# The trunk stage of a hybrid decoder layer: branch order, where inputs are split, and who issues the last stores

## The chip, the cores and the metric

The kernel runs on one NeuronCore of one Trainium2 chip. The metric is the device time of one execution in microseconds (us), the median of the runs shown. The engines are named as in the profile: PE (TensorE matmuls), PEld (its weight loads), DVE (VectorE), ACT (ScalarE), POOL (GpSimd) and SP (SyncE); SPq, ACTq and POOLq are the queues on which these engines issue transfers. A granted clock of 1.00 is TensorE at 2.4 GHz, 0.50 at 1.2 GHz.

## What is computed

The reference is one layer of a decoder for a prompt of 1024 tokens and 8 decoded sequences of 8 tokens, T = 1088 columns in all. Three branches (a gated recurrence `o_a`, a state space model with a gated unit `o_b`, sparse attention `o_c`) run on the normalised input; then comes the trunk, which the change is about:

```python
wb = w["w_branch"]
m = jax.nn.sigmoid(ga) * (o_a @ wb[0]) + jax.nn.sigmoid(gb) * (o_b @ wb[1]) + jax.nn.sigmoid(gc) * (o_c @ wb[2])
x = x + m @ w["w_out"]
gate, up = jnp.split(rms_norm(x, w["norm_ffn"]) @ w["w_gate_up"], [D_FF], axis=-1)
x = x + (jax.nn.silu(gate) * up) @ w["w_down"]
```

The width of the model is 1024, of a branch 512, of the feed-forward part 2816. All is float32.

## The kernel before

The stages run one behind another: projections, recurrence, compression, sample attention, prompt attention (`prompt_attention_stage`) and trunk (`trunk_stage`). A stage ends when all engines have met at a barrier. Everything is stored transposed, features on the 128 partitions and the 1088 tokens along the free dimension. Each engine has its own program in program order, and semaphores tie them together; nothing is planned at run time.

**Split products.** A float32 product is three passes in the faster format float32r: ACT copies a tile to its high part (`weights_hi`, L2728, for weights), DVE subtracts to get the low part (`weights_lo`, L2819), and PE adds low x high, high x low and high x high (`products`, L2636). Each pass goes over the 1088 columns in three pieces of 364, 364 and 360, so one contraction tile of 128 costs 9 matmuls.

**Prompt attention's end.** For each of 8 heads POOL waits for DVE's tiles and stores the head's output to `attn_rows` (L1900); at its end POOL waits for all stores to land, and then the barrier can be met. SP has by then loaded the gated unit's inputs ahead.

**Trunk, start.** PE transposes the state space model's rows (L2651) through PSUM and DVE copies them (L2836); then for 4 chunks PE multiplies with the gated unit's weights (L2659) and transposes two tiles of attention rows (L2643), ACT takes the sigmoid (L2733) and DVE the product (L2823). Inputs of the merge are high and low parts of the three branches, `br_hi` and `br_lo`: branch 0 (recurrence) in chunks 0:4, branch 1 (gated unit) in 4:8, branch 2 (attention) in 8:12, whose sample columns come by a transfer of their own. ACT splits branch 1 at L2751 and the sample columns of branch 2 at L2753; DVE's counterparts are L2832 and L2850.

**MERGE** makes 8 chunks of 128 features, in pairs over two weight slots `s`. A chunk is three branch products of 4 contraction tiles, in branch order 0, 1, 2, alternately into two sets of three PSUM banks. DVE multiplies each by its sigmoid (L2862), which frees the set (`set_free`), and adds them into `merged` (L2865, L2867). The sigmoids stand in `side(s)`, which lies in the same buffer as the later `in_hi`.

**OUT** has 8 units of 8 contraction tiles on `in_hi` and `in_lo`, the split of `merged` (ACT L2768, DVE L2877). They are made when all of `merged` is there, ACT's behind the split of both first weight slots. DVE adds each unit to x (L2887; x comes by one transfer, L2583), ACT squares it (L2775), DVE sums the squares (L2893), POOL stores it (L2616).

**UP** has 2 x 11 pairs of units (gate and linear part) and **DOWN** 2 x 8 units. UP's inputs are the split of x times the gain, into the same `in_hi` and `in_lo` (ACT L2787, DVE L2907), made when the last OUT unit has ended. Behind UP's first unit PE adds the squares over the partitions (L2703, a product with ones, into the set of banks 3 to 5), DVE adds epsilon (L2912), ACT takes the root (L2790) and DVE the reciprocal (L2916). Only then can DVE scale UP's results (L2928); ACT takes Silu (L2797) and only behind it splits the next weights.

**Weights** stream: SP loads a slot (L2559) when PE has ended the unit that read it, ACT and DVE split it. The low part lies in the slot itself.

**End.** DVE adds DOWN's units (L2958) and POOL stores them to `y_t` (L2622), the last of all included.

## Time and profile before

| | us |
|---|---|
| median of 3 runs | 3038.42 (3037.74 to 3042.3) |
| span of the profiled execution, first to last instruction | 3030.0 |
| PE busy | 2789.8 (92%) |
| PEld busy | 2559.6 (84%) |
| DVE busy | 1292.4 (43%) |
| ACT busy | 836.5 (28%) |
| POOL busy | 413.6 (14%) |
| mean granted TensorE clock | 0.953 |

The span leaves out what lies before the first and behind the last instruction, so it is shorter than the time of a run. Busy times overlap between engines. The chain of waits follows the work back from the last instruction to whatever released it. In the list of groups the matmuls of L2636 (all of MERGE, OUT, UP and DOWN) are the largest of PE. The profile gives a stretch's granted clock beside its busy time.

### The profile page before, as it was taken

What the parts mean: (1) busy time and instruction counts of PE and PEld (TensorE: products, weight loads), DVE (VectorE), ACT (ScalarE), POOL (GpSimd) and SP (SyncE); (2) the same over time, 40 slices, a digit from 0 to 9 for tenths busy, and PEclk for the clock granted to TensorE, in tenths of its full rate; (3) what the DMA queues carried; (4) which work ended last, traced back from release to release, by engine and by line L of the source; (5) the groups of instructions that cost most, each with busy time, mean ns of one, the idle gap of its engine ahead of it and who ended that gap; (6) DMA issues with size and microseconds to landing.
All of it is one profiled execution on the core that took longest, in us unless ns stands there. A gap on an engine that the chain in (4) does not pass through costs nothing. (4 is left out here: it accounts for less than half of the span.)

```text
span 3030.0 us, 46684 instructions
## 1 busy us (share of the span) xinstructions
PE 2789.8 (92%) x17082; PEld 2559.6 (84%) x17082; DVE 1292.4 (43%) x3010; ACT 836.5 (28%) x1559; POOL 413.6 (14%) x560
## 2 busy tenths in 40 slices
PE   6999998999997898878949999899999999999998
PEld 5888998988987666664638888699989999999998
DVE  7555412443443576324526666445343331233321
ACT  4221111012111344333526656422132220011110
POOL 2121000222221433227710000000000000000000
PEclk8999999999998899988969999999999999999999
DMA  3222223123232676568640112333211113211132
GB/s 130 89 82 68 67 87 127 70 97 109 82 112 64 205 209 200 151 172 229 197 102 26 50 50 73 128 116 144 94 50 42 48 49 110 91 42 42 42 106 87
DMA packets 194206, 305.99 MB, mean 101 GB/s; under 512 B 41423, under 2 KB 147086, under 8 KB 191942
## 3 DMA queue, kind: packets, MB, share of 16 engines
q1 hardware_dynamic: 155394, 221.13, 23.3%
q0 software_dynamic: 20400, 63.59, 6.0%
q10 hardware_dynamic: 18260, 19.36, 2.0%
q8 instruction: 81, 1.33, 0.2%
q14 instruction: 71, 0.58, 0.1%
HBM read 238.73 MB, written 78.24 MB: 105 GB/s over the span
## 5 line engine op out<-in xcount | busy, mean ns | idle before, releaser
L2636 PE MATMUL tr_ps<-tr_act_in_r,tr_w_hi 128*128 128x364 f32 (+1 forms) x2496 | 488.0, 331 | 0.0
L2636 PEld LDWEIGHTS tr_ps<-tr_act_in_r,tr_w_hi 128*128 128x128 f32 x2496 | 429.6, 190 | 0.0
L2636 PE MATMUL tr_ps<-tr_wide_r,tr_w_hi 128*128 128x364 f32 (+1 forms) x1632 | 315.8, 329 | 0.0
L2636 PE MATMUL tr_ps<-tr_act_in_r,tr_w_r 128*128 128x364 f32 (+1 forms) x1248 | 278.6, 332 | 14.0 <-DVE tr_act_in_r L2877 6.9
L2636 PEld LDWEIGHTS tr_ps<-tr_wide_r,tr_w_hi 128*128 128x128 f32 x1632 | 277.4, 188 | 0.0
L2636 PEld LDWEIGHTS tr_ps<-tr_act_in_r,tr_w_r 128*128 128x128 f32 x1248 | 219.7, 190 | 15.4 <-issue 15.4
L63 PE MATMUL hg_ps<-tokens_hi,gw_lo 128*128 128x364 f32 (+1 forms) x576 | 197.3, 343 | 21.3 <-ACT hg_g_stage L2267 8.8
L64 PE MATMUL hg_ps<-tokens_r,gw_hi 128*128 128x364 f32 (+1 forms) x576 | 193.0, 335 | 0.0
L65 PE MATMUL hg_ps<-tokens_hi,gw_hi 128*128 128x364 f32 (+1 forms) x576 | 192.9, 335 | 0.0
L2636 PE MATMUL tr_ps<-tr_wide_r,tr_w_r 128*128 128x364 f32 (+1 forms) x816 | 180.1, 329 | 3.3 <-DVE tr_wide_r L2832 3.3
L2728 ACT ACTIVATE tr_w_hi<-tr_w 128x1024 fp32r<-128x1024 f32 (+2 forms) x76 | 88.6, 1166 | 311.8 <-DMA tr_w<-w_down_in 184.7
L2819 DVE TENSOR_TENSOR tr_w_r<-tr_w,tr_w_hi 128x1024 fp32r<-128x1024 f32 (+2 forms) x76 | 103.6, 1364 | 152.9 <-ACT tr_w_hi L2728 152.8
L63 PE MATMUL np_ps<-wt_hi,tokens_r 128*128 128x388 f32 (+1 forms) x432 | 150.6, 349 | 15.8 <-DVE tokens_r L599 15.8
L1301 DVE TENSOR_TENSOR cc_raw_lo<-cc_ps,cc_raw_hi 128x256 fp32r<-128x256 f32 x264 | 98.5, 417 | 144.3 <-ACT cc_raw_hi L1110 144.3
L63 PE MATMUL cc_ps<-cc_raw_hi,cw_w_lo 128*128 128x512 f32 (+1 forms) x288 | 127.1, 441 | 26.9 <-DVE cc_raw_lo L1301 26.9
L1422 POOL DMA_DIRECT2D sa_v_pages<-cache_in x256 | 137.1, 536 | 89.4 <-issue 78.2
L64 PE MATMUL np_ps<-np_wt_r,tokens_hi 128*128 128x388 f32 (+1 forms) x432 | 147.3, 341 | 0.0
L65 PE MATMUL np_ps<-wt_hi,tokens_hi 128*128 128x388 f32 (+1 forms) x432 | 147.1, 340 | 0.0
L2636 PEld LDWEIGHTS tr_ps<-tr_wide_r,tr_w_r 128*128 128x128 f32 x816 | 141.3, 188 | 3.6 <-DVE tr_wide_r L2832 3.6
L1110 ACT ACTIVATE cc_raw_hi<-cc_ps 128x256 fp32r<-128x256 f32 x264 | 87.4, 384 | 194.2 <-PE cc_ps L1145 194.1
L63 PEld LDWEIGHTS hg_ps<-tokens_hi,gw_lo 128*128 128x128 f32 x576 | 111.5, 194 | 26.3 <-ACT hg_g_stage L2267 14.5
L1029 POOL COPY cc_paired<-cc_pages 128x512 f32<-128x512 f32 x132 | 86.5, 671 | 220.5 <-PE cc_ps L1145 123.7
(513 smaller groups left out, 5215.5 us busy)
## 6 DMA issues: line engine op xcount, KB each, us to landing
cc_pages<-cache_in SPq DMA_DIRECT2D x256, 128.0 KB, 3.1
tr_w<-w_gate_up_in SPq DMA_DIRECT2D x44, 512.0 KB, 3.4
sa_v_pages<-cache_in POOLq DMA_DIRECT2D x256, 64.0 KB, 2.6
proj_feat<-hg_g_stage POOLq DMA_DIRECT2D x24, 544.0 KB, 3.8
tr_act_in<-proj_feat SPq DMA_DIRECT2D x24, 544.0 KB, 5.2
gw<-w_gates_in SPq DMA_DIRECT2D x24, 512.0 KB, 4.0
sa_k_pages<-cache_in SPq DMA_DIRECT2D x192, 64.0 KB, 2.8
tr_w<-w_down_in SPq DMA_DIRECT2D x16, 704.0 KB, 4.0
```

What stands on the lines that cost most here:

```text
L63: pe.matmul(out, w_lo, x_hi, start=first, stop=False)
L64: pe.matmul(out, w_hi, x_lo, start=False, stop=False)
L65: return pe.matmul(out, w_hi, x_hi, start=False, stop=last)
L1029: pool.tensor_copy(paired[:, u], pages[:, u % SLOTS].rearrange("p t (s d) -> p s t d", d=HD)).then_inc(paired_set, 1)
L1110: last = act.activation(raw_hi[:, i % 2, g, :, 32 * m:32 * m + 32].rearrange("p j (u c) -> p u j c", u=2), ps[:, at % 4, :].rearrange("p ( ...
L1301: last = dve.tensor_tensor(dst, ps[:, at % 4, :].rearrange("p (u g c j) -> p u g j c", u=2, g=2, c=16)[:, :, g], hi, ALU.subtract)
L1422: pool.dma_start(v_pages[:, p % 2, h, 4 * n + a], cache[ids[a]][:, 384:512]).then_inc(v_in[p % 2], 16)
L2636: last = pe.matmul(ps[:, 3 * bs + c, 0:z - a], wp, xp[:, k, a:z], start=(k == 0 and n == 0), stop=(k == len(tiles) - 1 and n == 2))
L2728: act.activation(w_hi[:, s, 0:n], w[:, s, 0:n], ACT.Copy).then_inc(w_hi_set, 1)
L2819: dve.tensor_tensor(w_lo[:, s, 0:n], w[:, s, 0:n], w_hi[:, s, 0:n], ALU.subtract).then_inc(w_split, 1)
```

## The change

Five places change.

1. The store of attention's last head moves from POOL to SP, and the wait for its landing (`last_rows`) from the end of the attention stage to the head of SP's trunk program, ahead of its first load.
2. MERGE takes the branches in the order 0, 2, 1; ACT and DVE split the sample columns of branch 2 ahead of branch 1.
3. In the last MERGE chunk ACT and DVE split merged rows in between: rows 0 and 1 when the second last pair is merged, rows 2 to 4 behind the seventh chunk, rows 5 to 7 behind the eighth. `in_hi` gets another order of rows (`HI_ROW`); rows 6 and 7 of its buffer hold no sigmoids. The split of OUT's second weight slot comes last.
4. UP's inputs 0 to 6 are split under the last OUT unit, each when PE tells (`in_used`) that it has used the tile; the last OUT addition on DVE comes behind them. The variance matmul moves from behind UP's first unit to ahead of that unit's last contraction tile and into banks 3, 7 and 6, of which DVE frees bank 3 first. For UP's first pair ACT and DVE split the next weights ahead of Silu and of the scaling.
5. The last two stores of `y_t` move from POOL to SP.

The diff, cut to what this text speaks of:

```diff
 prompt_attention_stage, sync:
             ahead.load(sp, *ahead_in)
+            sp.wait_ge(S["tile_set"], NT * NH)
+            sp.dma_start(out_rows[:, (NH - 1) * HD:].rearrange("(n p) d -> p n d", p=P), out[:, (NH - 1) % 2]).then_inc(ahead.last_rows, 16)
 gpsimd:
-            for h in range(NH):
+            for h in range(NH - 1):
...
 trunk_stage:
-        in_lo, in_hi = act_in_r[:, 0], act_in_r[:, 1]
+        in_lo = act_in_r[:, 0]
+        HI_ROW = (6, 7, 0, 1, 2, 3, 4, 5)
+        in_hi = [act_in_r[:, 1, r] for r in HI_ROW]
+        ORDER = (0, 2, 1)
+        VAR_BANKS = (3, 7, 6)
...
 sync:
+            sp.wait_ge(glu.last_rows, 16)
             sp.dma_start(rows, c_rows.rearrange("(n p) c -> p n c", p=P)).then_inc(rows_in, 16)
...
+            for s in range(2):
+                sp.wait_ge(added, 3 * KD - 1 + s)
+                sp.dma_start(y_t[(KD - 2 + s) * P:(KD - 1 + s) * P, :], resid[:, s]).then_inc(y_last, 16)
+            sp.wait_ge(y_last, 32)
 gpsimd:
-                with pool.Fori(0, KD // 2) as i:
+                with pool.Fori(0, KD // 2 - h) as i:
 tensor, products:
+                    if used and k < len(tiles) - 1:
+                        last.then_inc(used, 1)
 MERGE:
-                    for b in range(3):
-                        pe.wait_ge(br_split, b + 1)
-                        bs = (3 * s + b) % 2
+                    for j, b in enumerate(ORDER):
+                        pe.wait_ge(br_split, j + 1)
+                        bs = (3 * s + j) % 2
...
 OUT:
-            with pe.Fori(1, pairs) as i:
+            with pe.Fori(1, pairs - 1) as i:
                 for s in range(2):
                     out_unit(i, s)
+            out_unit(pairs - 1, 0)
+            out_unit(pairs - 1, 1, None, in_used)
 UP:
-                    up_unit(0, 0, lambda k: pe.wait_ge(in_split, KD + k + 1))
-                    pe.wait_ge(ones_set, 1)
-                    pe.wait_ge(summed, KD + 2)
-                    pe.wait_ge(set_free[1], SETS_UP + 1)
-                    for c, (a, z) in enumerate(THIRDS):
-                        last = pe.matmul(ps[:, 3 + c, 0:z - a], ones[:], ssq[:, a:z], start=True, stop=True)
-                    last.then_inc(var_mm, 1)
+                    def square_sums(k):
+                        pe.wait_ge(in_split, KD + k + 1)
+                        if k == KD - 1:
+                            pe.wait_ge(ones_set, 1)
+                            pe.wait_ge(summed, KD + 2)
+                            pe.wait_ge(set_free[1], SETS_UP + 1)
+                            for bank, (a, z) in zip(VAR_BANKS, COLS[::-1]):
+                                last = pe.matmul(ps[:, bank, 0:z - a], ones[:], ssq[:, a:z], start=True, stop=True)
+                            last.then_inc(var_mm, 1)
+                    up_unit(0, 0, square_sums)
 scalar:
+            act.wait_ge(c_in, 16)
+            act.activation(br_hi[:, 8:12, TP:T], branch[:, 8:12, TP:T], ACT.Copy).then_inc(br_hi_set, 1)
             act.wait_ge(glu_set, NK)
             act.activation(br_hi[:, 4:8], branch[:, 4:8], ACT.Copy).then_inc(br_hi_set, 1)
-            act.wait_ge(c_in, 16)
-            act.activation(br_hi[:, 8:12, TP:T], branch[:, 8:12, TP:T], ACT.Copy).then_inc(br_hi_set, 1)
...
-            for s in range(2):
-                weights_hi(0, OUT[0], s, KD)
-            act.wait_ge(merged_set, KD + 2)
-            for k in range(KD):
-                act.activation(in_hi[:, k], merged[:, k], ACT.Copy).then_inc(in_hi_set, 1)
+            for k in range(2):
+                act.wait_ge(merged_set, k + 3)
+                act.activation(in_hi[k], merged[:, k], ACT.Copy).then_inc(in_hi_set, 1)
+            weights_hi(0, OUT[0], 0, KD)
+            for k in range(2, KD):
+                act.wait_ge(merged_set, KD + 1 + (k >= 5))
+                act.activation(in_hi[k], merged[:, k], ACT.Copy).then_inc(in_hi_set, 1)
+            weights_hi(0, OUT[0], 1, KD)
...
-            act.wait_ge(mm, 2 * KD + 2)
             for k in range(KD):
-                if k == KD - 1:
+                if k < KD - 1:
+                    act.wait_ge(in_used, k + 1)
+                else:
+                    act.wait_ge(mm, 2 * KD + 2)
                     act.wait_ge(added, KD)
-                act.activation(in_hi[:, k], wide[:, k], ACT.Copy, scale=gain[:, k:k + 1]).then_inc(in_hi_set, 1)
+                act.activation(in_hi[k], wide[:, k], ACT.Copy, scale=gain[:, k:k + 1]).then_inc(in_hi_set, 1)
...
 vector:
+            merge_chunk(pairs - 1, 0, next_tiles[MERGE])
+            merged_lo(0, 2)
+            dve.wait_ge(sig, KD)
+            take_product(pairs - 1, 1, 0)
+            merged_lo(2, 4)
+            take_product(pairs - 1, 1, 1)
+            merged_lo(4, 5)
+            take_product(pairs - 1, 1, 2)
+            merge(pairs - 1, 1)
+            merged_lo(5, KD)
+            weights_lo(pairs - 1, u0 + 2, 1, next_tiles[MERGE])
...
             add_out(pairs - 1, 0)
             sum_squares(pairs - 1, 0)
+            dve.wait_ge(const_in, 16)
+            for k in range(KD - 1):
+                scaled_lo(k)
             add_out(pairs - 1, 1)
+            scaled_lo(KD - 1)
             sum_squares(pairs - 1, 1)
...
-            for banks, row in bank_parts(1, rstd):
-                dve.tensor_scalar(row, banks, 1.0 / D, EPS, ALU.mult, ALU.add)
+            for bank, (a, z) in zip(VAR_BANKS, COLS[::-1]):
+                last = dve.tensor_scalar(rstd[:, a:z], ps[:, bank, 0:z - a], 1.0 / D, EPS, ALU.mult, ALU.add)
+                if bank == VAR_BANKS[0]:
+                    last.then_inc(set_free[1], 1)
             dve.drain().then_inc(var_set, 1)
-            dve.sem_inc(set_free[1], 1)
...
-                def up_chunk(i, n_next):
+                def up_chunk(i, n_next, weights_first=False):
+                    if weights_first:
+                        weights_lo(i, u0 + 2, 0, n_next)
                     dve.drain()
                     dve.wait_ge(mm, i * 2 + (u0 + 3))
                     scaled(0, gated)
                     dve.drain().then_inc(g_set, 1)
-                    weights_lo(i, u0 + 2, 0, n_next)
+                    if not weights_first:
+                        weights_lo(i, u0 + 2, 0, n_next)
...
+                if h == 0:
+                    up_chunk(0, n, True)
+                with dve.Fori(1 - h, pairs - 1) as i:
                     up_chunk(i, n)
```

## Rows read from the trace of the kernel before

**Rows 1.** The chain of waits, trunk stage: start us, us, what.

```profile
1971.62 138.28 PE tr_ps L2636 x828
...
2109.97 3.16 DMA tr_w<-w_out_in
...
2116.82 98.03 PE tr_ps L2636 x576
...
2218.01 13.81 PE tr_ps L2636 x72
2231.82 1.84 PE tr_ps L2703 x6
...
2249.84 771.43 PE tr_ps L2636 x4608
```

**Rows 2.** Timeline at attention's end (start us, us, [idle before]); DMA issue.

```profile
1913.78 0.28 DVE L2106 SCALAR_TENSOR_TENSOR pa_out<-pa_ps,pa_cols,pa_out 128x64 f32<-128x64 f32 x1
1914.35 0.89 POOL L1900 DMA_DIRECT2D attn_rows<-pa_out  x1 [38.89 <-DVE pa_out L2106]
1919.33 7.79 PE L2651 MATMUL tr_ps<-tr_ident,tr_act_in 128*128 128x128 f32 x36 [6.31 <-PEq L97]
...
attn_rows<-pa_out POOLq DMA_DIRECT2D x1, 256.0 KB, 3.2
```

**Rows 3.** Stretches, PE: from:to, us, busy (count), granted clock, DMA share, GB/s.

```profile
1919.30:1921.00 1.70, 1.67 (x8) 0.50 0.57 61
...
2219.70:2222.50 2.80, 2.80 (x11) 0.51 0.02 6
```

**Rows 4.** Stretch of all engines; the clock comes third last.

```profile
2250.00:3022.00 772.00, 771.26 (x4608) 770.96 (x4608) 210.14 (x218) 121.77 (x109) 7.99 (x15) 1.00 0.19 65
```

**Rows 5.** Timeline where MERGE begins.

```profile
1962.99 3.85 ACT L2751 ACTIVATE tr_wide_r<-tr_wide 128x4352 fp32r<-128x4352 f32 x1
...
1971.62 0.77 PE L2636 MATMUL tr_ps<-tr_wide_r,tr_w_r 128*128 128x364 f32 x3 [3.28 <-DVE tr_wide_r L2832]
```

**Rows 6.** Timeline from MERGE to OUT; load of x (KB, us to landing).

```profile
2103.92 1.35 DVE L2862 TENSOR_TENSOR tr_act_in<-tr_act_in,tr_ps 128x728 f32<-128x728 f32 x2 [4.58 <-PE tr_ps L2636]
...
2112.72 1.29 DVE L2867 TENSOR_TENSOR tr_act_in<-tr_act_in 128x1088 f32<-128x1088 f32 x1
...
2114.12 8.10 ACT L2768 ACTIVATE tr_act_in_r<-tr_act_in 128x1088 fp32r<-128x1088 f32 x8
...
2115.38 9.70 DVE L2877 TENSOR_TENSOR tr_act_in_r<-tr_act_in,tr_act_in_r 128x1088 fp32r<-128x1088 f32 x8
...
2116.82 1.25 PE L2636 MATMUL tr_ps<-tr_act_in_r,tr_w_r 128*128 128x364 f32 x3 [6.94 <-DVE tr_act_in_r L2877]
...
tr_wide<-x_t_in SPq DMA_DIRECT2D x1, 4352.0 KB, 13.9
```

**Rows 7.** Timeline from OUT to UP, DVE.

```profile
2207.31 1.23 DVE L2819 TENSOR_TENSOR tr_w_r<-tr_w,tr_w_hi 128x1024 fp32r<-128x1024 f32 x1 [0.55 <-ACT tr_w_hi L2728]
...
2216.51 10.19 DVE L2907 SCALAR_TENSOR_TENSOR tr_act_in_r<-tr_wide,tr_gain,tr_act_in_r 128x1088 fp32r<-128x1088 f32 x8 [0.29 <-issue]
```

**Rows 8.** Timeline of UP's first pair.

```profile
2235.31 0.74 PE L2636 MATMUL tr_ps<-tr_act_in_r,tr_w_r 128*128 128x364 f32 x3 [1.67 <-DVEq L2914]
...
2243.59 1.35 DVE L2928 TENSOR_TENSOR tr_wide<-tr_ps,tr_rstd 128x728 f32<-128x728 f32 x2 [0.39 <-issue]
...
2249.84 1.27 PE L2636 MATMUL tr_ps<-tr_act_in_r,tr_w_r 128*128 128x364 f32 x3 [2.24 <-DVE tr_w_r L2819]
```

**Rows 9.** Chain at the end; DMA issues (count, KB, us to landing).

```profile
3022.28 0.49 DVEq L2960
...
3023.45 0.52 POOL y_t_out L2622
...
proj_feat<-hg_g_stage POOLq DMA_DIRECT2D x24, 544.0 KB, 3.8
...
hgrn_t<-hg_o ACTq DMA_DIRECT2D x4, 544.0 KB, 2.7
```

More of the change, by code:

```diff
@@ L1794, in __init__ @@
         self.loaded = new_sem("glu_loaded")
+        self.last_rows = new_sem("last_rows")
     def load(self, engine, rows_in, w_in, ident_in):
@@ L1901, in _ @@
             for x in range(2):
-                pool.wait_ge(out_stored[x], 16 * (NH // 2))
+                pool.wait_ge(out_stored[x], 16 * len(range(x, NH - 1, 2)))
         @block.tensor
@@ L2633, in products @@
                     wh, wl = w_hi[:, ws, wk], w_lo[:, ws, wk]
-                    for n, (wp, xp) in enumerate(((wl, hi), (wh, lo), (wh, hi))):
+                    for n, (wp, xp) in enumerate(((wl, hi[k]), (wh, lo[:, k]), (wh, hi[k]))):
                         for c, (a, z) in enumerate(THIRDS):
-                            last = pe.matmul(ps[:, 3 * bs + c, 0:z - a], wp, xp[:, k, a:z], start=(k == 0 and n == 0), stop=(k == len(tiles) - 1 and n == 2))
+                            last = pe.matmul(ps[:, 3 * bs + c, 0:z - a], wp, xp[:, a:z], start=(k == 0 and n == 0), stop=(k == len(tiles) - 1 and n == 2))
+                    if used and k < len(tiles) - 1:
+                        last.then_inc(used, 1)
                 return last
@@ L2714, in down_unit @@
                     pe.wait_ge(set_free[s], i + (set_use(s, h) + KH + 1))
-                    products(s, s, range(n), hid_hi, hid_lo, at_tile).then_inc(mm, 1)
+                    products(s, s, range(n), [hid_hi[:, k] for k in range(n)], hid_lo, at_tile).then_inc(mm, 1)
                 down_unit(0, 0, lambda k: pe.wait_ge(hid_split, h * KH + k + 2))
@@ L2847, in _, with take_product, merge @@
                     weights_lo(0, 0, 1, 12)
-            branch_lo(1)
-            dve.wait_ge(br_hi_set, 3)
+            dve.wait_ge(br_hi_set, 2)
             dve.tensor_tensor(br_lo[:, 8:12, TP:T], branch[:, 8:12, TP:T], br_hi[:, 8:12, TP:T], ALU.subtract)
             dve.drain().then_inc(br_split, 1)
+            branch_lo(1)
             u0, pairs, n = MERGE
-            def merge_chunk(i, s, n_next):
-                dve.wait_ge(sig, i * 2 + (s + 1))
-                for b in range(3):
-                    bs = (3 * s + b) % 2
-                    dve.wait_ge(br_mm, i * 6 + (3 * s + b + 7))
-                    for banks, row in bank_parts(bs, side(s)[:, b]):
-                        last = dve.tensor_tensor(row, row, banks, ALU.mult)
-                    last.then_inc(set_free[bs], 1)
+            def take_product(i, s, j):
+                b, bs = ORDER[j], (3 * s + j) % 2
+                dve.wait_ge(br_mm, i * 6 + (3 * s + j + 7))
+                for banks, row in bank_parts(bs, side(s)[:, b]):
+                    last = dve.tensor_tensor(row, row, banks, ALU.mult)
+                last.then_inc(set_free[bs], 1)
+            def merge(i, s):
                 dve.drain()
@@ L2867, in merge_chunk, with merged_lo @@
                 dve.tensor_tensor(flat(merged[:, bass.ds(i * 2 + s, 1)]), side(s)[:, 0], side(s)[:, 2], ALU.add).then_inc(merged_set, 1)
+            def merge_chunk(i, s, n_next):
+                dve.wait_ge(sig, i * 2 + (s + 1))
+                for j in range(3):
+                    take_product(i, s, j)
+                merge(i, s)
                 weights_lo(i, u0 + 2, s, n_next)
+            def merged_lo(first, last):
+                for k in range(first, last):
+                    dve.wait_ge(in_hi_set, k + 1)
+                    dve.tensor_tensor(in_lo[:, k], merged[:, k], in_hi[k], ALU.subtract).then_inc(in_split, 1)
             with dve.Fori(0, pairs - 1) as i:
@@ L2872, in _ @@
                     merge_chunk(i, s, n)
-            for s in range(2):
-                merge_chunk(pairs - 1, s, next_tiles[MERGE])
-            for k in range(KD):
-                dve.wait_ge(in_hi_set, k + 1)
-                dve.tensor_tensor(in_lo[:, k], merged[:, k], in_hi[:, k], ALU.subtract).then_inc(in_split, 1)
+            merge_chunk(pairs - 1, 0, next_tiles[MERGE])
[9 more added lines that the diff above has]
+            weights_lo(pairs - 1, u0 + 2, 1, next_tiles[MERGE])
             u0, pairs, n = OUT
```

36 lines of the change are left out of this document (20 added, 16 removed).

## The prediction

> **What bounds the kernel now.** I read the engine table first, then the chain of waits in order of time, then the timeline around each break of that chain. TensorE is busy for most of the span, so the question is where it stops. In the trunk stage the chain is TensorE work but for five breaks [rows 1]: the start of the stage, the second branch, the first unit of OUT, the first unit of UP with the variance behind it, and the store that ends the kernel. The diff touches these five places and none besides. What a break costs is its idle time plus the slow restart behind it. The unit of measure is 138.28 / 828 = 0.167 us a matmul [rows 1]; 36 matmuls (a branch product) take 6.0 us, 72 (an OUT or UP unit) 12.0 us, one contraction tile of 9 takes 1.5 us. Against it 576 matmuls of OUT took 98.03 - 96.2 = 1.8 us too long, the first UP unit 13.81 - 12.0 = 1.8, and the 4608 after the variance 771.43 - 769.5 = 1.9 [rows 1]; each came behind an idle PE, and in one of them the granted clock was 0.51 [rows 3], the 1.2 GHz level. The 828 matmuls behind 3.28 us of idle show no such loss [rows 1, 5].
>
> **Part 1, start of the stage.** The last attention result is written by DVE at 1913.78 + 0.28 = 1914.06; Pool's store starts at 1914.35 and lands 3.2 us later, at 1917.55; PE starts the trunk at 1919.33, 1.78 us behind the landing [rows 2]. After the change SP issues that store and the wait for it stands at the head of SP's trunk queue, so the barrier waits for the issue alone. No SP issue of this shape is in the trace; its price lies between 0 and Pool's own 0.89 [rows 2]; I take 0.5, so the trunk starts at 1914.06 + 0.5 + 1.78 = 1916.35 and gains 3.0 (2.5 to 3.5). The new wait holds back SP's whole trunk queue (attention rows, hgrn_t, weights, c_t, gain, gates): they start at about 1917.4 instead of 1919.3, earlier too, by 1 us less than PE. The first use of these loads on PE is the transposes behind the first GLU chunk, over 10 us into the stage, so this costs nothing; with no cover it would cost that 1 us. A second effect: the transposes at the start run at a clock of 0.50 [rows 3], behind 6.31 us of idle [rows 2]. The idle becomes 3.3 us. Behind 3.28 us PE went on at full rate [rows 5], behind 3.16 (2214.85 to 2218.01) it fell [rows 1, 3]. The gain is between 0 and half of the 7.79 us that the 36 transposes took [rows 2]; as DVE copies pace them I take 0.5.
> The Trainium skill (TensorE: Matmul & The Clock Gate, section on the HAM clock gate) says that the throttled state is the default and activity releases it; the two idle times of about 3.2 us show both outcomes. By the rule alone this second gain is 0, and the sum 0.5 smaller.
>
> **Part 2, branches as 0, 2, 1.** Branch 1 (GLU) is split last: ACT takes 3.85 us from 1962.99, then DVE, and PE stood 3.28 us until 1971.62 for it [rows 5], from 1968.3 on. Branch 2 lacks only the sample columns, 256 elements a partition instead of 4352, so 3.85 / 17 = 0.23 us and a fixed start, an estimate of 0.4 each on ACT and DVE. ACT now does it at 1963, so it is ready near 1965, before PE ends branch 0. PE then runs branch 2 to 1974.3. The GLU split moves 0.4 later, to about 1972; DVE's product of branch 0, 1.35 us [rows 6], frees the banks for the third product at 1973.4. Gain 3.3, with 0.9 to spare (0 to 3.3).
>
> **Part 3, MERGE to OUT.** PE stood 6.94 us [rows 6] because the last merge ended at 2112.72 + 1.29 = 2114.0, ACT had a weight split ahead of the merged rows, and DVE one ahead of the first low part [rows 6]. After the change rows 0 to 4 are split under the last merge chunk. DVE is idle 4.58 us before each product [rows 6]; it fits two splits of 1.21 (9.70 / 8) into the first gap, two into the next, one into the third. The first two delay the end of chunk 7's first product from 2103.92 - 4.58 = 2099.3 to 2101.7; PE wants its banks at 2103.9, so 2.2 us cover it; without cover the price is these 2.4 us. PE starts OUT at 2109.9 and takes 7.5 us over rows 0 to 4, to 2117.4. Rows 5 to 7 follow the merge at 2114.0: ACT 1.0 each (8.10 / 8), DVE 1.2 each, so ready at 2116.4, 2117.6, 2118.8, each ahead of PE. The second unit's weights, moved behind them, are split by 2120.1; PE needs them at 2121.9. Next late: x_t, issued right behind OUT's second weight load (2109.97 [rows 1]) as before, 13.9 us to landing [rows 6], so about 2124.3. The first addition, 1.35, waits for it after a memset, then square, sum and weight split, all of 1.1 to 1.3 us: about 2131.4, wanted by PE at 2134. Sharing the DMA engines with the next weight load (512 KB, 3.16 us alone [rows 1]) takes up to 1.7 of these 2.6. Gain 6.9 + 1.8 = 8.7 (5 to 8.7).
>
> **Part 4, OUT to UP and the variance.** The input splits of UP begin under the last OUT unit, tile by tile as PE signals. DVE is the slower: 10.19 / 8 = 1.27 each, from the weight split's end at 2207.31 + 1.23 = 2208.5 [rows 7]: seven end at 2217.5, the first at 2209.8, long before PE wants it at 2214.85. Then the last addition (1.35, as a product, and a drain) to 2219.3, row 7's split to 2221.7, square and sum to 2223.5. PE reaches tile 7 at 2214.85 + 10.5 = 2225.4, so the variance matmul, 1.84 us [rows 1], starts unhindered. The wait for in_used on ACT has no one behind it who is late, and the last x1 store, 3 us later, is wanted only at 2237. The second UP unit starts 1.5 us behind the variance; of its banks only one is shared, and DVE frees it after 64 columns. Then the tightest place: from the end of the variance matmul, at 2231.82 + 1.84 = 2233.66, to the end of the scaling of the first UP result, at 2243.59 + 1.35 [rows 8], were 11.3 us. After the change the weight split (1.23 [rows 7], with its waits 1.4) and a third small instruction (0.2) join it: 12.9. PE has 1.5 + 12.0 = 13.5 us of work beside it. It fits with 0.6 us. The weight split, for which PE stood 2.24 us [rows 8], then no longer waits behind Silu. Gain: idle 3.2 (2214.85 to 2218.01 [rows 1]), 1.7 and 2.2 [rows 8], restarts 1.8 + 1.9, together 10.8 (7 to 11).
>
> **Part 5, the end.** DVE's last drain ended at 3022.28 + 0.49 = 3022.77, Pool's store started at 3023.45 [rows 9]. SP had OUT's second weight load going 0.07 us behind PE's end (1971.62 + 138.28 = 2109.90 to 2109.97 [rows 1]), so SP starts 0.6 earlier. A 544 KB store lands in 2.7 us from ACT's queue and 3.8 from Pool's [rows 9]; SP's own store of this size is not in the trace. Bounds 0.6 and 1.7; I take 1.2, the middle.
> The Trainium skill (DMA: Bandwidth & Descriptors, Specifications) gives a first byte after about 1 us on the gpsimd path and 0.6 on the sync path; by it the end would gain 0.6 + 0.4 = 1.0 and the sum fall by 0.2.
>
> **The sum.** 3.0 + 0.5 + 3.3 + 8.7 + 10.8 + 1.2 = 27.5 us against the profiled span of 3030.0, so 3002.5. The median of the runs lies 3038.42 - 3030.0 = 8.4 above that span; it is what stands around the span, which the change leaves alone. Forecast 3010.9, 0.9% faster.
>
> **The rivals.** *A new wait in UP.* If the chain of Part 4 is 1 to 2 us longer than I made it, PE stands before the second pair of UP for 1 or 2 us and restarts slowly: 1.5 + 1.9 = 3.4 back, 3014.3. For it: 0.6 us to spare on a sum of ten steps. Late x_t (Part 3) or late banks in Part 2 have the same size; two of the three together give 3018. *The barrier still waits for the store.* Then Part 1 does not do what it says: 3010.9 + 3.5 = 3014.4; the trace has no stage end without such a wait to compare with, so nothing excludes it. *The gains are given back and more, slower than before.* PE would run from 1962 to the end without a break. Should the granted clock of the long UP and DOWN stretch fall under such a load, 771 us at a clock below 771 / (771 + 27.5) = 0.966 eat all of it; at 0.95 the stretch takes 771 / 0.95 - 771 = 40.6 us longer, and the time is 3010.9 + 40.6 = 3051.5. Against it: 772 us at a granted clock of 1.00 in one piece [rows 4]. *Half a fall*, a clock of 0.97 to 0.975, would cost some 22 us and leave it within 0.2%: about 3033.
>
> **How the numbers follow.** Forecast as it stands, within 2.5 us: 0.57. One or two of the small waits, or the barrier: 0.35, at 3014 to 3018. No difference that can be told: 0.05. Slower: 0.03. The range goes from 3008.0 (Part 1's clock and the upper ends of Parts 1 and 5, together some 3 us) to 3018.5 (two small waits). A difference of 0.2%, 6 us, is about what a measurement of this kernel can tell from none; so faster 0.92, same 0.05, slower 0.03.
>
> **What would show it.** In the profile after: PE's first trunk transpose under 3 us behind DVE's last attention result; no idle PE at the second branch, the first OUT unit, the first two UP units, and a granted clock of 1.00 over each; the chain of waits one piece of TensorE from the first merge product to the last DOWN unit; the last store on SP's queue. The prediction is wrong if PE waits for w_split or set_free in the second pair of UP, for added in OUT, or if the trunk still starts 5 us behind attention.

## The result, and the profile after

The changed kernel takes 3008.18 us, the median of four runs (3000.61 to 3012.8), against 3038.08 for the four of the kernel before beside them: a ratio of 0.990 (95%: 0.9883 to 0.9917), 29.9 us less. Timed again later it took 3005.15 (five runs; ratio 0.9897, 0.9877 to 0.9917). The forecast was 3010.9 with a range from 3008.0 to 3018.5: the first median stands 0.2 us above the range's lower end, the second 2.9 below it.

Single runs lie up to 19 us apart (before: 3028.78 to 3047.49; changed: 3000.61 to 3012.8), so I compare stretches inside the profiled executions. From the end of DVE's last attention result to the end of the span the kernel before takes 3030.0 - 1914.06 = 1115.94 us and the changed one 3011.3 - 1925.35 = 1085.95: **29.99 us less, all of it from attention's end on**. The 27.5 us forecast fall short by 2.5.

The chain of waits of the changed kernel, trunk stage (start us, us, what), answers [rows 1]. Line numbers have moved: L2650 is now `products`, L2723 the variance matmul.

```profile
1926.75 4.90 PE tr_ps L2667 x20
...
1969.49 250.92 PE tr_ps L2650 x1503
2220.41 1.94 PE tr_ps L2723 x6
2222.35 783.21 PE tr_ps L2650 x4689
```

From the first product of the merge to the last of DOWN nothing but TensorE is on the chain, at 250.92 / 1503 = 0.167 us a matmul. The breaks of [rows 1, 5, 6, 8] inside the stage are gone, and those at its two ends are shorter. PE to PE, the merge and OUT (1440 matmuls) went from 252.77 us (1962.08 to 2214.85) to 240.4, which is 12.4 less, and the rest up to the last DOWN unit from 806.42 to 795.67, 10.75 less.

The start of the stage in the changed kernel's timeline (start us, us, [idle before]) answers [rows 2]:

```profile
1925.07 0.28 DVE L2109 SCALAR_TENSOR_TENSOR pa_out<-pa_ps,pa_cols,pa_out 128x64 f32<-128x64 f32 x1
1925.38 0.37 SPq L1892 DMA_DIRECT2D attn_rows<-pa_out  x1
1926.75 7.58 PE L2667 MATMUL tr_ps<-tr_ident,tr_act_in 128*128 128x128 f32 x36 [2.44 <-PEq L97]
```

PE starts 1.40 us behind DVE's end; before it was 5.27. That is 3.87 us where I had 3.0. At the end of the kernel, PE's last matmul to the end of the span went from 8.73 us (3021.27 to 3030.0) to 5.74 (3005.56 to 3011.3), 2.99 where I had 1.2. SP's last store, which answers [rows 9]:

```profile
3007.08 0.35 SPq L2620 DMA_DIRECT2D y_t_out<-tr_wide  x1
```

What I missed at both ends shows in the list of the instructions that close a stage (the line of its `with`). The kernel before, attention (L1810) and trunk (L2493); columns are engine, operation, count, ns min/median/max, first and last start:

```profile
L1810 DVEq DRAIN  x1: 292/292/292, 1913.8 to 1913.8; - x1
L1810 POOLq DRAIN  x1: 707/707/707, 1917.8 to 1917.8; - x1
...
L2493 SPq DRAIN  x1: 7/7/7, 2994.7 to 2994.7; - x1
L2493 POOLq DRAIN  x1: 2012/2012/2012, 3026.6 to 3026.6; - x1
```

And the changed kernel:

```profile
L1811 POOLq DRAIN  x1: 625/625/625, 1882.3 to 1882.3; - x1
L1811 SPq DRAIN  x1: 123/123/123, 1925.8 to 1925.8; - x1
...
L2496 POOLq DRAIN  x1: 1849/1849/1849, 2978.4 to 2978.4; - x1
L2496 SPq DRAIN  x1: 7/7/7, 3010.0 to 3010.0; - x1
```

A queue closes its part of a stage with a drain. Pool's took 0.7 and 2.0 us, stood behind Pool's last wait, and everything else waited for it. With the last store and wait on SP, Pool's drains run 43 and 32 us earlier, beside other work, and SP's own are short. In the prediction the first was hidden in "1.78 us behind the landing", which I carried over as the price of the barrier; the second had no term at all.

### The profile page after: what moved, and what is told of

Its sections match the earlier page's. It is cut to its first block and busy times, and to the rows that moved or that the text cites. A ratio compares the mean times of both kernels' runs of the same rounds, so it can differ in the third digit from the quotient of the medians.

```text
span 3011.3 us, 46655 instructions
## 1 busy us (share of the span) xinstructions
PE 2798.2 (93%) x17082; PEld 2566.3 (85%) x17082; DVE 1296.3 (43%) x3011; ACT 826.9 (27%) x1550; POOL 412.9 (14%) x557
## 5 line engine op out<-in xcount | busy, mean ns | idle before, releaser
L2650 PE MATMUL tr_ps<-tr_act_in_r,tr_w_hi 128*128 128x364 f32 (+1 forms) x2496 | 485.1, 330 | 0.0
L2650 PEld LDWEIGHTS tr_ps<-tr_act_in_r,tr_w_hi 128*128 128x128 f32 x2496 | 426.9, 189 | 0.0
L2650 PE MATMUL tr_ps<-tr_wide_r,tr_w_hi 128*128 128x364 f32 (+1 forms) x1632 | 316.0, 329 | 0.0
L2650 PEld LDWEIGHTS tr_ps<-tr_wide_r,tr_w_hi 128*128 128x128 f32 x1632 | 277.6, 188 | 0.0
L2650 PE MATMUL tr_ps<-tr_act_in_r,tr_w_r 128*128 128x364 f32 (+1 forms) x1248 | 276.8, 330 | 0.0
L2650 PEld LDWEIGHTS tr_ps<-tr_act_in_r,tr_w_r 128*128 128x128 f32 x1248 | 218.2, 189 | 0.5 <-issue 0.5
L2650 PE MATMUL tr_ps<-tr_wide_r,tr_w_r 128*128 128x364 f32 (+1 forms) x816 | 180.1, 329 | 0.0
L2650 PEld LDWEIGHTS tr_ps<-tr_wide_r,tr_w_r 128*128 128x128 f32 x816 | 141.6, 188 | 0.1
```

Source lines behind the costliest of these rows:

```text
L2650: last = pe.matmul(ps[:, 3 * bs + c, 0:z - a], wp, xp[:, a:z], start=(k == 0 and n == 0), stop=(k == len(tiles) - 1 and n == 2))
```

## The experiments

Each undoes one piece of the change, or adds one, and is measured inside its trace: by the interval at a stage end, or by PE's stretch from the first merge product to the variance matmul (250.92 us after the change) or to the last DOWN unit (1036.07). Those that undo a piece ran once each. That is enough for prices of some tenths, as the pieces that an experiment leaves alone repeat: the 1503 matmuls took 250.92 or 250.95 us and the 4689 behind the variance 783.21 or 783.25 in every trace whose chain shows them whole. "Theory" and "rival" are what was expected before the run.

**The four at the stage ends.** e_store_pool takes Part 1 back; Pool's loop stores all eight heads again:

```
-            sp.wait_ge(S["tile_set"], NT * NH)
-            sp.dma_start(out_rows[:, (NH - 1) * HD:].rearrange("(n p) d -> p n d", p=P), out[:, (NH - 1) % 2]).then_inc(ahead.last_rows, 16)
...
-            for h in range(NH - 1):
+            for h in range(NH):
```

> Part 1 alone undone: the last head's store is issued and waited for by Pool inside the attention stage again. Measured from the end of DVE's last attention result to PE's first trunk transpose (5.27 us in the kernel before, 1.40 after the change) and from that same DVE end to the end of the span (1085.95 after the change). Theory (landing wait plus Pool's drain behind it, 0.7 us, both were on the path): 5.2 to 5.3 us, the stretch 1089.9, and a drain of about 0.7 us on Pool directly behind its wait. The prediction as it stood (landing and issue only, 3.0 us): 4.4 us, 1089.0. Rival (the gain at this place came from the shorter last head or another accident of the execution, not from the moved store): 1.4 us, 1086.

Its timeline at the end of attention, and its drain there:

```profile
1916.40 0.28 DVE L2106 SCALAR_TENSOR_TENSOR pa_out<-pa_ps,pa_cols,pa_out 128x64 f32<-128x64 f32 x1
1916.98 0.89 POOL L1900 DMA_DIRECT2D attn_rows<-pa_out  x1 [38.90 <-DVE pa_out L2106]
...
1921.96 1.30 PE L2663 MATMUL tr_ps<-tr_ident,tr_act_in 128*128 128x128 f32 x5 [6.31 <-PEq L97]
```

```profile
L1810 POOLq DRAIN  x1: 707/707/707, 1920.4 to 1920.4; - x1
```

Measured 1921.96 - 1916.68 = 5.28 us, the stretch 1090.1 and the drain back in its place, as the theory had it. e_store_spwait leaves the store on SP and moves only the wait back, from the head of SP's trunk queue to the end of its attention queue:

```
             sp.dma_start(out_rows[:, (NH - 1) * HD:].rearrange("(n p) d -> p n d", p=P), out[:, (NH - 1) % 2]).then_inc(ahead.last_rows, 16)
+            sp.wait_ge(ahead.last_rows, 16)
...
-            sp.wait_ge(glu.last_rows, 16)
```

> Only the place of the wait is undone: SP issues the last head's store, but waits for its landing inside the attention stage, so the barrier waits for the transfer as it did before the change; Pool's queue ends early. Same measure as in e_store_pool (1.40 us after the change, 5.27 before). Theory (of the 3.9 us about 2.6 are the landing and the rest Pool's later start and its drain, which SP does not have): 3.9 to 4.1 us. Rival A (the landing is all of it, drains cost nothing): 5.2. Rival B (the queue is all of it, the landing costs nothing): 1.4.

Its timeline there:

```profile
1926.11 0.28 DVE L2110 SCALAR_TENSOR_TENSOR pa_out<-pa_ps,pa_cols,pa_out 128x64 f32<-128x64 f32 x1
...
1930.00 1.30 PE L2667 MATMUL tr_ps<-tr_ident,tr_act_in 128*128 128x128 f32 x5 [4.64 <-PEq L97]
```

Measured 1930.00 - 1926.39 = 3.61 us, a little under the theory's 3.9 and far from both rivals. So of the 3.87 us the landing is 3.61 - 1.40 = 2.2, and Pool's later start, slower landing and longer drain are the other 1.7. e_end_pool takes Part 5 back:

```
-                sp.wait_ge(added, 3 * KD - 1 + s)
-                sp.dma_start(y_t[(KD - 2 + s) * P:(KD - 1 + s) * P, :], resid[:, s]).then_inc(y_last, 16)
-            sp.wait_ge(y_last, 32)
...
-                with pool.Fori(0, KD // 2 - h) as i:
+                with pool.Fori(0, KD // 2) as i:
```

> Part 5 alone undone: Pool issues and waits for the last two stores again. Measured from PE's last matmul to the end of the span: 8.73 us in the kernel before, 5.74 after the change. Theory (Pool's drain of 2.0 us behind its last landing is on the path, beside a later issue and a slower landing): 8.7 us. The prediction as it stood (issue and landing only, 1.2 us): 6.9. Rival (the end's 3.0 us are scatter between executions): 5.7.

```profile
L2496 POOLq DRAIN  x1: 2012/2012/2012, 2994.4 to 2994.4; - x1
```

Measured 2997.7 - 2989.02 = 8.68 us, as the theory had it, with Pool's drain back at the end. e_end_spwait lets Pool issue the last two stores, but SP still wait for them:

```
-                sp.wait_ge(added, 3 * KD - 1 + s)
-                sp.dma_start(y_t[(KD - 2 + s) * P:(KD - 1 + s) * P, :], resid[:, s]).then_inc(y_last, 16)
             sp.wait_ge(y_last, 32)
...
+                pool.wait_ge(added, 3 * KD - 1 + s)
+                pool.dma_start(y_t[(KD - 2 + s) * P:(KD - 1 + s) * P, :], resid[:, s]).then_inc(y_last, 16)
```

> Pool issues the last two stores, SP waits for their landing on a semaphore of its own, so Pool reaches its drain while the last transfer runs. Same measure as e_end_pool. Theory (the drain is a price of its own at the end of Pool's queue that can run beside the transfer): 6.6 to 6.9 us, about 2 us less than with Pool's own wait. Rival A (the drain cannot end before the transfers that Pool issued have landed, and takes its 2 us behind them): 8.7. Rival B (the gain of Part 5 lies in SP's issue and landing alone): 8.7 also, but with Pool's drain over before the landing.

The queues at the end of its trunk:

```profile
L2496 POOLq DRAIN  x1: 3777/3777/3777, 3003.1 to 3003.1; - x1
L2496 SPq COMPARE_BRANCH  x1: 38/38/38, 3005.8 to 3005.8; - x1
```

Measured 3008.2 - 3001.08 = 7.1 us, 1.6 less than e_end_pool: between the theory and its rivals, nearer the theory. Not all of the 1.6 is the drain's: outside its loop Pool also starts the store 0.4 us earlier, 1.8 us behind PE's last matmul (3002.86) instead of 2.2 (2991.18 in e_end_pool). The other 1.2 is the part of the drain that ran beside the transfer. It began there, but took 3.78 us instead of 2.01 and ended 1.1 us behind the landing that SP saw, so it was hidden in part only. Why it grows isn't settled.

**The breaks of the trunk.** e_order012 restores the order of the branches; ACT and DVE split branch 1 (the gated unit, GLU) ahead of branch 2's sample columns again:

```
-        ORDER = (0, 2, 1)
+        ORDER = (0, 1, 2)
```

> Part 2 alone undone: the branches are split and multiplied as 0, 1, 2 again. Measured from the first matmul of the merge to the variance matmul (250.92 us after the change, in one piece) and over the trunk. Theory (PE waits for the split of the GLU branch, as in the kernel before, and runs on at full rate behind it): 254.2 us, with one idle time of 3.3 us before the second branch and the granted clock at 1.00 behind it. Rival A (the wait also brings a slow restart): 256.0. Rival B (the earlier start of the stage has already given the splits their time, or the wait is made up for later): 251 to 252.

The second branch in its timeline; then the 4 us from there as a stretch of all engines, in e_order012 and, behind it, in the kernel before (columns as in [rows 4]):

```profile
1973.08 0.84 PE L2650 MATMUL tr_ps<-tr_wide_r,tr_w_r 128*128 128x364 f32 x3 [3.29 <-DVE tr_wide_r L2864]
```

```profile
1973.00:1977.00 4.00, 3.92 (x14) 3.92 (x15) 1.71 (x4) 1.23 (x1) 0.00 (x0) 0.58 0.00 0
```

```profile
1971.60:1975.60 4.00, 3.98 (x24) 3.99 (x25) 1.65 (x3) 1.17 (x1) 0.00 (x0) 1.00 0.00 0
```

Measured 256.0 us, as rival A had it. The idle time is the 3.3 us of [rows 5], but the clock falls behind it here and costs 1.7 us more; in the kernel before it stayed at 1.00. e_merge_late splits the merged rows behind the merge and behind the weights of OUT, on ACT (shown) and on DVE:

```
-            for k in range(2):
-                act.wait_ge(merged_set, k + 3)
-                act.activation(in_hi[k], merged[:, k], ACT.Copy).then_inc(in_hi_set, 1)
-            weights_hi(0, OUT[0], 0, KD)
-            for k in range(2, KD):
-                act.wait_ge(merged_set, KD + 1 + (k >= 5))
+            for s in range(2):
+                weights_hi(0, OUT[0], s, KD)
+            act.wait_ge(merged_set, KD + 2)
+            for k in range(KD):
                 act.activation(in_hi[k], merged[:, k], ACT.Copy).then_inc(in_hi_set, 1)
-            weights_hi(0, OUT[0], 1, KD)
```

> Part 3 alone undone: the merged rows are split behind the last merge, and the weights of OUT ahead of them. Same measure, first merge matmul to the variance matmul, 250.92 us after the change. Theory (6.9 us of idle PE and 1.8 us of a slow restart): 259.6, with a granted clock near 0.5 for the first 2 us or more behind the idle time. Rival A (the idle time alone, the 1.8 us were something else): 257.8. Rival B (the splits are paced by their engines either way, and less than half comes back): under 255.

The start of OUT in its timeline, and the stretch from there:

```profile
2115.21 0.94 PE L2650 MATMUL tr_ps<-tr_act_in_r,tr_w_r 128*128 128x364 f32 x2 [7.25 <-DVE tr_act_in_r L2907]
```

```profile
2115.20:2119.20 4.00, 3.99 (x13) 4.00 (x14) 4.00 (x4) 4.00 (x5) 0.00 (x0) 0.50 0.97 418
```

Measured 260.2 us, 9.3 more than after the change: 7.25 idle and 2 from running at half clock. That is the theory, 0.6 over its figure. e_up_late begins the split of UP's inputs behind the last OUT unit (ACT's wait, then DVE's order):

```
-                if k < KD - 1:
-                    act.wait_ge(in_used, k + 1)
+                if k == 0:
+                    act.wait_ge(mm, 2 * KD + 2)
...
-            for k in range(KD - 1):
-                scaled_lo(k)
             add_out(pairs - 1, 1)
-            scaled_lo(KD - 1)
+            for k in range(KD):
+                scaled_lo(k)
```

> Of Part 4 only the split of UP's inputs under the last OUT unit is undone: it begins behind that unit, as before. The variance matmul stays inside UP and the weight split ahead of Silu. Measured from the first merge matmul to PE's last matmul (1036.07 us after the change). Theory (3.2 us of idle PE and 1.8 us of a slow restart): 1041.1, with a granted clock near 0.5 in the first UP unit. Rival A (the idle time alone; the 1.8 came with the rest of the place): 1039.3. Rival B (the unit would then be paced by DVE's splits and the variance matmul would wait for the sum of squares as well): 1043 or more.

The start of UP in its timeline, and the stretch from there:

```profile
2206.58 0.64 PE L2650 MATMUL tr_ps<-tr_act_in_r,tr_w_r 128*128 128x364 f32 x1 [3.19 <-DVE tr_act_in_r L2951]
```

```profile
2206.50:2212.50 6.00, 5.92 (x20) 5.95 (x21) 6.00 (x5) 6.00 (x7) 0.00 (x0) 0.52 0.24 96
```

Measured 1042.06 us, 6.0 more: 3.2 idle as in the theory, and 6 us at a clock of 0.52, which cost 2.8 instead of 1.8. By the number alone it lies midway between the theory and rival B, but rival B's mechanism is not there: behind the 3.2 us PE doesn't idle again, neither in the unit nor at the variance matmul. e_var_behind puts the variance matmul behind the first UP unit, where DVE frees the three banks together:

```
-        VAR_BANKS = (3, 7, 6)
+        VAR_BANKS = (3, 4, 5)
...
                     up_unit(0, 0, square_sums)
+                    pe.wait_ge(ones_set, 1)
+                    pe.wait_ge(summed, KD + 2)
+                    pe.wait_ge(set_free[1], SETS_UP + 1)
+                    for bank, (a, z) in zip(VAR_BANKS, THIRDS):
+                        last = pe.matmul(ps[:, bank, 0:z - a], ones[:], ssq[:, a:z], start=True, stop=True)
+                    last.then_inc(var_mm, 1)
```

e_silu_first splits the next weights behind Silu in the first pair too, on ACT (shown) and on DVE:

```
-                if h == 0:
-                    up_chunk(0, n, True)
-                with act.Fori(1 - h, pairs - 1) as i:
+                with act.Fori(0, pairs - 1) as i:
```

> Of Part 4 only the place of the variance matmul is undone: it stands behind the first UP unit again, in the banks of the second. Same measure (1036.07 us after the change). Theory (PE idles 1.7 us until DVE has taken the sums out of the banks; the slow restart of 1.9 us belongs to the longer wait for the weights, which stays removed): 1037.8. Rival A (this idle time alone brings the slow restart): 1039.7. Rival B (neither is seen, since the chain behind the variance has 1 us to spare): 1036.1 to 1036.8.

> Of Part 4 only the order of the next weights' split in the first UP pair is undone: ACT and DVE do it behind Silu again. Measured from the first merge matmul to PE's last matmul (1036.07 us after the change). Theory (the weights come 16.2 us behind the variance matmul, as in the kernel before, against 13.5 us of work on PE, and the idle time of 2.7 us brings the slow restart of 1.9): 1040.5 to 1041. Rival A (the idle time alone): 1038.6 to 1039. Rival B (with the other parts in place the weights come in time anyway): 1036.1.

PE's wait in the timeline and the piece behind it in the chain, first of e_var_behind, then of e_silu_first:

```profile
2219.65 0.74 PE L2650 MATMUL tr_ps<-tr_act_in_r,tr_w_r 128*128 128x364 f32 x3 [1.67 <-DVEq L2966]
```

```profile
2219.65 781.96 PE tr_ps L2650 x4680
```

```profile
2227.11 0.75 PE L2650 MATMUL tr_ps<-tr_act_in_r,tr_w_r 128*128 128x364 f32 x3 [2.74 <-DVE tr_w_r L2849]
```

```profile
2227.11 771.45 PE tr_ps L2650 x4608
```

Measured 1037.90 and 1040.58 us, as both theories had it. The 1.67 us of idle came without a loss of clock (781.96 / 4680 = 0.167), the 2.74 us with one (771.45 - 4608 x 0.167 = 1.8). So in [rows 1] the 1.9 us behind the variance belonged to the wait for the weights.

**The rival "a new wait in UP".** e_chain2 lengthens the chain behind the variance:

```
             dve.reciprocal(rstd[:], rstd[:])
             dve.drain()
+            for _ in range(2):
+                dve.tensor_copy(linear[:], rstd[:])
+                dve.drain()
```

> Two copies of 1088 elements a partition by DVE, each with a drain, stand between the reciprocal and the scaling of the first UP result; the copies are read by nobody, and nothing else is changed. They lengthen the chain of Part 4 by their own measured time. Measured from the first merge matmul to PE's last matmul (1036.07 us after the change). Theory (PE has 1.0 us more work beside that chain than the chain is long): PE idles for what the copies and drains take less 1.0 us, before the second pair of UP and nowhere else, 0.5 to 2 us in all. Rival A (the chain has more cover than I read, so nothing is seen): 1036.1. Rival B (the short idle time brings a slow restart): up to 2 us more than the idle time.

Its timeline: the copies, the first scaling, and PE's wait:

```profile
2223.83 1.53 DVE L2973 COPY tr_linear<-tr_rstd 128x1088 f32<-128x1088 f32 x2
...
2226.83 1.35 DVE L2985 TENSOR_TENSOR tr_wide<-tr_ps,tr_rstd 128x728 f32<-128x728 f32 x2
2228.24 0.43 PE L2650 MATMUL tr_ps<-tr_act_in_r,tr_w_r 128*128 128x364 f32 x1 [0.58 <-DVE tr_wide L2985]
```

The copies with their drains add 1.6 us (2223.83 to 2225.44, where the next of DVE's work begins), PE idles 0.58: 1.0 us was to spare, and what PE waits for is the scaling of the first UP result, as the prediction named it. The clock stayed at 1.00 behind it, so there is no slow restart. The whole stretch is 0.84 longer; the 0.26 that the idle time doesn't explain I can't place.

**Scatter.** before_again is the kernel before without any edit:

> The kernel before, executed once more. Its idle times are known: 5.3 us at the start of the stage, 3.3 at the second branch, 6.9 at OUT, 3.2, 1.7 and 2.2 around UP; the losses of clock behind them were 0.2, 0, 1.8, 1.8 and 1.9 us. Theory (whether a clock loss follows an idle time of 2 to 3.5 us changes from execution to execution): idle times the same to 0.1 us, at least one loss different by over 1 us, the trunk stretch from DVE's last attention result 1114 to 1118 us against 1115.9. Rival (each place has its fixed loss): the same losses to 0.3 us and 1115.7 to 1116.2.

Its chain, as [rows 1]:

```profile
1986.12 139.77 PE tr_ps L2636 x828
...
2132.89 98.08 PE tr_ps L2636 x576
...
2234.13 13.82 PE tr_ps L2636 x72
...
2265.97 771.46 PE tr_ps L2636 x4608
```

Its trunk took 3046.1 - 1929.03 = 1117.1 us. Against [rows 1] three pieces repeat to 0.05 us, and the first is 1.5 longer: behind the same idle time at the second branch (3.25 us) the clock fell this time. That is the theory. What scatters far more is the attention ahead of the trunk. Pool's store behind each head shows its period: two intervals in the timeline of the kernel before and two in that of before_again, each with the stretch of a long one (all engines, clock third last):

```profile
1709.38 0.89 POOL L1900 DMA_DIRECT2D attn_rows<-pa_out  x1 [39.44 <-DVE pa_out L2106]
1749.71 0.89 POOL L1900 DMA_DIRECT2D attn_rows<-pa_out  x1 [39.45 <-DVE pa_out L2106]
1793.91 0.89 POOL L1900 DMA_DIRECT2D attn_rows<-pa_out  x1 [43.31 <-DVE pa_out L2106]
```

```profile
1750.00:1793.00 43.00, 41.76 (x281) 38.04 (x282) 25.23 (x130) 25.29 (x75) 0.60 (x1) 0.88 0.13 44
```

```profile
1632.85 0.92 POOL L1900 DMA_DIRECT2D attn_rows<-pa_out  x1 [70.71 <-DVE pa_out L2106]
1677.08 0.89 POOL L1900 DMA_DIRECT2D attn_rows<-pa_out  x1 [43.31 <-DVE pa_out L2106]
1724.33 0.89 POOL L1900 DMA_DIRECT2D attn_rows<-pa_out  x1 [46.36 <-DVE pa_out L2106]
```

```profile
1677.00:1723.00 46.00, 44.47 (x278) 40.44 (x278) 25.42 (x130) 25.69 (x76) 0.89 (x1) 0.81 0.13 41
```

A head takes 40.3 us at a clock of 1.00, 44.2 at a mean of 0.88 and 47.2 at 0.81. In every trace of this study one to three of the six or seven intervals between Pool's stores are long, not always the same ones. What makes the clock fall in one head and not in the next stays open. after_again repeats the changed kernel:

> The changed kernel, executed again and timed beside e_more_sp on one chip. Theory (only the attention heads scatter, by 4 us a head whose clock falls; the trunk repeats): trunk stretch from DVE's last attention result to the end of the span 1085.3 to 1086.5 us against 1085.95, 250.92 and 783.21 us in its two long pieces of PE, and a median of the runs of 3004 to 3011 us. Rival (the trunk scatters as well, as a gapless trunk would feel every fall of the clock): pieces longer by a us or more.

Its two pieces are 250.92 and 783.21 us again, its trunk 3000.6 - 1914.43 = 1086.2, as the theory had it. The trunk repeats to 0.2 us, and the whole execution was 10.7 us shorter.

**A further version.** Pool waits last at two earlier stage ends too. e_more_sp moves the store and wait of the sample attention (shown) and the last two of the projection's features to SP:

```
+            sp.wait_ge(ot_copied, NP2)
+            sp.dma_start(out_t[:, TP:T].rearrange("(h d) t -> d h t", d=HD), out_cols[:].rearrange("d h b q -> d h (b q)")).then_inc(stored, 16)
+            sp.wait_ge(stored, 16)
...
-            pool.wait_ge(ot_copied, NP2)
-            pool.dma_start(out_t[:, TP:T].rearrange("(h d) t -> d h t", d=HD), out_cols[:].rearrange("d h b q -> d h (b q)")).then_inc(stored, 16)
-            pool.wait_ge(stored, 16)
```

> The changed kernel, and in two earlier stages the last stores go from Pool's queue to SP's with their waits: the single last store of the sample attention, and the last two feature stores of the projection. In the changed kernel Pool's drains behind them take 5.36 us (1547.8 to 1553.2) and 1.05 us (506.9 to 507.9) while all other engines stand at the barrier. Theory (Pool's drain at the end of a stage is on the path when Pool waits last, and runs beside other work when SP waits last): 5.4 to 6 us less from ACT's last copy of the sample attention to the start of the next stage (9.9 us in the changed kernel, from 1544.68 to 1554.6), 1.5 to 2.2 us less at the projection, Pool's drains as long as before but over by then; together 7 to 8 us faster than the changed kernel, about 3001 by the median, a ratio to the kernel before near 0.988. Rival A (the drain waits with the barrier and is paid wherever the store is): under 1 us faster. Rival B (SP's store costs what the drain saved, by a slower start): 2 to 4 us faster.

The end of the sample attention, timeline and Pool's drain, in the changed kernel and then in e_more_sp:

```profile
1544.41 0.27 ACT L1490 ACTIVATE sa_out_cols<-sa_ps 64x128 f32<-64x128 f32 x1 [3.56 <-PE sa_ps L1640]
...
1554.69 0.51 SPq L1877 DMA_DIRECT2D pa_ks_t<-heads_t  x1
```

```profile
L1341 POOLq DRAIN  x1: 5358/5358/5358, 1547.8 to 1547.8; - x1
```

```profile
1542.15 0.27 ACT L1496 ACTIVATE sa_out_cols<-sa_ps 64x128 f32<-64x128 f32 x1 [3.56 <-PE sa_ps L1646]
1542.45 0.64 SPq L1419 DMA_DIRECT2D sample_attn_t<-sa_out_cols  x1
1546.76 0.48 SPq L1883 DMA_DIRECT2D pa_ks_t<-heads_t  x1
```

```profile
L1347 POOLq DRAIN  x1: 5847/5847/5847, 1524.5 to 1524.5; - x1
```

From ACT's last copy to the next stage 10.0 us became 4.3, and at the projection, from DVE's last copy, 6.55 (502.93 to 509.48) became 4.48 (501.83 to 506.31): 7.7 us, as the theory has it. Pool's drain behind the sample attention is still 5.8 us long, but begins 18 us ahead of ACT's last copy. Median 3001.27 (six runs); its ratio, 0.9893 (0.9871 to 0.9916), can't be told from that of the changed kernel, so both were timed on one chip:

> The kernel of e_more_sp once more, so that it and the changed kernel are timed on one chip. Theory (7.7 us saved at two stage ends, as its trace showed): 6 to 10 us under after_again by the median. Rival (the saved time shifts the attention heads and is lost there): within 3 us.

3005.15 us for the changed kernel (3002.03 to 3011.3), 2998.06 for this one (2994.7 to 2998.68; ratio to the kernel before 0.9864, 0.9842 to 0.9885): 7.1 us less. It has the lowest median of the kernels. The intervals of the two ratios still overlap, from 0.9877 to 0.9885, though on that chip its longest run is below the changed kernel's shortest; what is shown beyond that is the 7.7 us in the trace.

## Why the prediction was right, and which step failed

The mechanism held: the five breaks shrank where the text said, and no new wait came. What failed is the size of two terms, the two stage ends: "1914.06 + 0.5 + 1.78" in Part 1 and "Bounds 0.6 and 1.7; I take 1.2" in Part 5. Both priced Pool's store and left out its drain behind the last wait, 0.7 and 2.0 us. So the gain was 30.0 instead of 27.5, and both terms lie outside the bounds given for them.

- **Part 1: 3.0 forecast, 3.87 measured.** SP's issue took 0.4 instead of 0.5, and behind it came 1.0 instead of 1.78, because Pool's drain of 0.7 lay in the 1.78 and went with the store. The clock term (0.5) was 0.2 in this pair: the stage's start up to the first GLU product took 8.13 us instead of 8.31, its first 3.3 us still at a clock of 0.50, behind 2.44 us of idle. In the other executions with this start it took 7.4 to 8.3, and in before_again 7.83, so the 0.2 is within scatter and the term stays open. By the Trainium skill's rule weighed there (TensorE: Matmul & The Clock Gate, on the HAM clock gate) it is 0; the runs can't tell that from 0.5.
- **Parts 2 and 3: 3.3 + 8.7 = 12.0 forecast, 12.4 measured.** Both breaks are gone without a new wait. The terms as single prices were less firm: undone one by one they cost 5.1 and 9.3, as the clock fell behind each, and behind the 7.25 us it cost 2.0. The load of x, named as next late, came 14.8 us behind its issue (2114.06 to 2128.9) instead of 13.9, and the third unit's weights were ready at 2135.1, with PE wanting them at 2137.8: 2.7 us to spare, where the prediction had 2.6.
- **Part 4: 10.8 forecast, 10.75 measured**, and its three steps apart cost 6.0, 1.8 and 4.5. That is 1.5 more than together: undone alone, the first lost 1.0 more to the clock, and the third left PE idle for 2.74 us instead of 2.24. The tightest place had 1.0 us to spare where I had 0.6: from the variance matmul's end to the end of the first scaling took 2234.81 - 2222.35 = 12.5 us instead of 12.9. So the rival *a new wait in UP* would have needed a chain over 1.0 us longer than it was; in e_chain2, 1.6 longer, PE did wait.
- **Part 5: 1.2 forecast, 2.99 measured.** The store alone did what the step said: from the end of DVE's drain to the landing 3.6 us (3022.77 to 3026.4) became 2.7 (3007.05 to 3009.8), 0.9 less, with SP 0.03 us behind DVE. By the Trainium skill (DMA: Bandwidth & Descriptors, Specifications) the estimate was 1.0 less; the 0.9 measured agrees. The rest is Pool's drain of 2.0 us, for which I had no term.
- **The sum.** 27.5 became 30.0. The miss of 2.5 is the two drains, 0.7 and 2.0; the smaller errors cancel (the parts above add up to 30.2, and the stretch from the first GLU product to the merge took 0.2 longer). The prediction said what would be next late in each stall of PE, but at the two stage ends it took the time between landing and start as one fixed price and didn't look up which instructions filled it.
- **"What stands around the span", 8.4 us,** is wrong: a run is 1.5 us longer than its own span (3012.8 against 3011.3). The other 6.9 were scatter: the profiled execution of the kernel before ran some 7 us under the median of its timed runs; it had one long head, before_again has three. It did no harm, as 3002.5 + 8.4 is 3038.42 - 27.5; with the measured 30.0 the same step gives 3008.4, against 3008.18. That it fits to 0.2 us is luck: the second set of the changed kernel's runs has 3005.15.
- **The range** reached 3 us down for the terms. The drains used up 2.5 of them, and nothing was allowed for how few runs a median of this kernel rests on; the medians of the two sets of the changed kernel's runs lie 3 us apart, and the second is outside. The range leaned up instead, to new waits that didn't come.
- **The other rivals.** The barrier didn't wait for the store (e_store_spwait shows what that would cost, 2.2 us, not 3.5). The clock of the long UP and DOWN stretch held at 1.00 over 755 us of PE without a gap, in the changed kernel as in [rows 4] (the clock comes third last):

```profile
2250.00:3005.00 755.00, 755.00 (x4522) 755.00 (x4521) 203.50 (x210) 108.61 (x98) 7.48 (x14) 1.00 0.19 66
```

## What to carry to other kernels

Where a stage ends, list what every queue does between its last wait and the barrier: a queue that must drain for microseconds should wait last nowhere, and its final store and wait go to one that drains in nanoseconds. Price an idle time of PE as the idle time itself plus a loss of clock that may or may not come, and keep both ends. Where something ahead of the change scatters by more than the change is worth, compare the same stretch in two traces, not two totals.

## What the runs showed of the hardware

- Pool's drain at a stage end took 0.2 to 5.8 us and repeats to 10 ns between executions with the same work: 5358 ns behind the sample attention in all 14 traces where its store is Pool's, 707 and 625 with eight and seven stores of attention, 2012 and 1849 with 24 and 22 of the trunk (82 ns for one store more in both). It isn't the count alone: 24 stores of another stage left 0.21 us, and begun beside the last transfer instead of behind its landing the drain of the trunk took 3.78 us (e_end_spwait). SP's took 7 to 137 ns.
- From the merge on, behind an idle time of PE, the clock fell from 1.00 or didn't: not after 0.58 and 1.7 us; after 2.2 to 2.7 it did; after 3.2 to 3.3 it stayed at 1.00 once (the second branch, before) and fell in five other cases, one of them the same place in before_again; after 7 it fell. A fall cost 1.5 to 2.8 us.
